# First loads on a second queue, tables loaded by hand and another order of ScalarE's work in a decoder layer

## The edit

Five edits, all of order and place; what is computed stays the same.

1. Loads: the first block of projection weights and the first input (in two halves of 512 columns, with semaphores `x_first` and `x_in`) are issued by ScalarE behind `colv`, no longer by SyncE. `rows`, `real` and `posi` are issued by ScalarE behind the third step's `uh`; the small exponential that waited for them moves from the third step to the seventh.
2. First step: `uh` is made in halves, and TensorE takes the first half (4 matmuls), then the second. The warm-up has four parts (6, 14, 6, 3), the last two behind the waits for the weights and the modulation. `angles()` moves on VectorE from ahead of the eight steps to behind the K/V weights.
3. ScalarE's tables are loaded by hand, eight of them where ten were loaded automatically.
4. C tiles: VectorE convolves the second C tile right behind the first, ahead of the last `kv_copy`; ScalarE applies both silus and loads the next table ahead of the last chunk's squares, and rounds a block (`MID0 + NSPLIT + 4`) ahead of the softplus.
5. `decays` move from behind the rounding of a block to ahead of it, and the silu table is loaded right behind `segment_exp` and ahead of `query_latent_high`.

```diff
             def first_inputs(k):
+                if k == 0:
+                    return
                 weights(k)
...
             act.dma_start(colv[:], colv_in).then_inc(cols_in, 16)
-            act.dma_start(rows[:], rows_in[0].partition_broadcast(P)).then_inc(const_in, 16)
-            act.dma_start(real[:], real_in).then_inc(const_in, 16)
-            act.dma_start(posi[:], pos_in_d).then_inc(const_in, 16)
+            act.preload_act_table_set("natural_log_exp_and_others")
+            act.dma_start(raw_of(0), weight_source(0)).then_inc(w_in[0], 16)
+            act.dma_start(xin[:, 0, 0:HB], xt_in[0, :, 0:HB]).then_inc(x_first, 16)
+            act.dma_start(xin[:, 0, HB:S], xt_in[0, :, HB:S]).then_inc(x_in[0], 16)
...
                 if k == 2:
+                    act.dma_start(rows[:], rows_in[0].partition_broadcast(P)).then_inc(const_in, 16)
+                    act.dma_start(real[:], real_in).then_inc(const_in, 16)
+                    act.dma_start(posi[:], pos_in_d).then_inc(const_in, 16)
+                if k == 6:
                     act.wait_ge(const_in, 48)
                     act.activation(nega, nega, ACT.Exp).then_inc(nega_ready, 1)
...
             c_copy(1)
+            c_silu_of(0)
+            c_silu_of(1)
+            act.preload_act_table_set("natural_log_exp_and_others")
             kv_squares(7)
+            high(MID0 + NSPLIT + 4)
...
-            after(AT_X[2, 1] - 1, decays)
-            for g in range(2):
-                after(AT_X[2, 1] - 1, c_silu_of, g)
+            before(AT_X[2, 1] - 1, decays)
...
             after(AT_X[3, 0], keep_state, 0)
+            after(AT_X[3, 0], table, "silu_and_others")
             after(AT_X[3, 0], silu, 4)
...
+            after(AT_X[6, 1] - 1, table, "natural_log_exp_and_others")
             after(AT_X[6, 1] - 1, segment_exp)
+            after(AT_X[6, 1] - 1, table, "silu_and_others")
...
             scale_bias()
-            angles()
             for k in range(KT):
                 modulation(k)
...
             dve.wait_ge(u_hi, KT)
+            angles()
...
             c_conv_of(0)
+            c_conv_of(1)
             kv_copy(7)
...
             ins.then_inc(kr_ready, 1)
-            c_conv_of(1)
```

52 lines of the change are left out of this document (43 added, 9 removed).

## The computation

```python
mod = c @ w_ada + b_ada
shift, scale, gate = mod[:, :D_MODEL], mod[:, D_MODEL:2 * D_MODEL], mod[:, 2 * D_MODEL:]
u = x * (1.0 + scale[:, None, :]) + shift[:, None, :]
proj = u @ w_in
q_lat, kv_lat, z_attn, xbc, dt_raw, z_ssm = split_last(proj, IN_SPLITS)
o_attn = mla_branch(q_lat, kv_lat, positions, ...) * jax.nn.silu(z_attn)
o_ssm = ssd_branch(xbc, dt_raw, z_ssm, ...)
mixed = jnp.concatenate([o_attn, o_ssm], axis=-1) @ w_out
return layer_norm(DEEPNORM_ALPHA * x + gate[:, None, :] * mixed, ln_g, ln_b)
```

## Where the time went without the edit

| | before |
|---|---|
| runs | 354.69, 353.53, 352.93 us; median 353.53 |
| profiled execution | 353.85 us, span of its slowest core 352.1 us (1.75 us lie outside the span) |
| spans of the eight cores | 345.7 to 352.1 us |
| TensorE busy, 1764 matmuls | 320.3 us, 91% |
| VectorE busy | 215.6 us, 61% |
| ScalarE busy | 161.6 us, 46% |
| GpSimd busy | 139.2 us, 40% |

### Its profile

The page is one execution under the profiler, slowest core; times in us unless marked ns, Lnnn a source line. Parts: engine busy times, 40 slices in busy tenths (PEclk is TensorE's granted clock), DMA queues, the critical chain, the costliest instruction groups (busy, mean ns, idle before and its releaser), DMA issues.

```text
span 352.1 us, 4741 instructions; the slowest of 8 cores (345.7 to 352.1 us)
## 1 busy us (share of the span) xinstructions
PE 320.3 (91%) x1764; PEld 276.0 (78%) x1764; DVE 215.6 (61%) x361; ACT 161.6 (46%) x276; POOL 139.2 (40%) x118
## 2 busy tenths in 40 slices
PE   7189999999997979999999998899999989999990
PEld 5068888999995868788888877788888969898850
DVE  1399888799559953249532205397696435362946
ACT  2043235861443461544444555665373343655540
POOL 1000000422227665769686646642420241647422
PEclk9769999999998989999999999999999999999997
DMA  4999997111032424334443443365385083535401
GB/s 95 297 320 316 325 313 261 33 45 47 0 99 87 144 66 116 94 90 119 133 136 118 122 119 97 115 207 209 123 262 186 5 313 102 185 114 199 160 0 60
DMA packets 22086, 51.32 MB, mean 146 GB/s; under 512 B 2992, under 2 KB 4144, under 8 KB 21808
## 3 DMA queue, kind: packets, MB, share of 16 engines
q1 hardware_dynamic: 20192, 45.69, 42.7%
q10 hardware_dynamic: 1872, 5.33, 4.7%
HBM read 50.49 MB, written 0.52 MB: 145 GB/s over the span
## 4 chain that ended last, share of the span: by engine, by line
PE 74%; DMA 7%; ACT 6%; DVE 5%; POOL 3%; issue 3%; ACTq 0%; POOLq 0%; DVEq 0%
PE banks L502 16%; PE banks L504 16%; PE banks L503 16%; PE banks L524 5%; PE banks L530 4%; PE banks L531 4%; DMA posi<-pos 3%; PE banks L658 3%; POOL wl L462 2%; ACT wh L922 2%; PE banks L643 2%; DMA raw<-w_out 2%; DMA raw<-w_xbc 2%; PE banks L742 1%; PE banks L823 1%
## 5 line engine op out<-in xcount | busy, mean ns | idle before, releaser
L462 POOL TENSOR_TENSOR wl<-raw,wh 128x512 fp32r<-128x512 f32 (+1 forms) x81 | 107.5, 1344 | 177.1 <-ACT wh L922 177.1
L922 ACT ACTIVATE wh<-raw 128x512 fp32r<-128x512 f32 (+1 forms) x91 | 54.6, 619 | 96.5 <-PE banks L504 33.9
L502 PE MATMUL banks<-uh,wh 128*128 128x512 f32 (+1 forms) x112 | 43.6, 389 | 3.0 <-POOL wl L462 2.8
L504 PE MATMUL banks<-uh,wl 128*128 128x512 f32 (+1 forms) x112 | 42.7, 382 | 0.0
L503 PE MATMUL banks<-ul,wh 128*128 128x512 f32 (+1 forms) x112 | 42.6, 380 | 0.0
L1345 DVE SCALAR_TENSOR_TENSOR cx<-banks,colv_sb,cx 128x1023 f32<-128x1023 f32 (+2 forms) x21 | 26.9, 1282 | 0.7
L502 PEld LDWEIGHTS banks<-uh,wh 128*128 128x128 f32 x112 | 21.5, 192 | 7.2 <-POOL wl L462 3.1
L524 PE MATMUL banks<-uh,wh 128*128 128x512 f32 x64 | 17.6, 421 | 9.5 <-ACT uh L935 9.5
L530 PE MATMUL banks<-ul,wh 128*128 128x512 f32 x64 | 25.1, 392 | 0.0
L531 PE MATMUL banks<-uh,wl 128*128 128x512 f32 x64 | 24.9, 389 | 0.0
L504 PEld LDWEIGHTS banks<-uh,wl 128*128 128x128 f32 x112 | 21.4, 191 | 4.0
(11 more groups left out here) (260 smaller groups left out, 751.4 us busy)
## 6 DMA issues: line engine op xcount, KB each, us to landing
raw<-w_z SPq DMA_DIRECT2D x32, 256.0 KB, 2.8
wada<-w_ada_rows SPq DMA_DIRECT2D x7, 1024.0 KB, 13.7
raw<-w_out SPq DMA_DIRECT2D x18, 256.0 KB, 4.2
xin<-xt SPq DMA_DIRECT2D x8, 512.0 KB, 14.5
raw<-w_xbc SPq DMA_DIRECT2D x16, 256.0 KB, 2.7
wgate<-w_gate ACTq DMA_DIRECT2D x8, 512.0 KB, 5.5
more<-w_out SPq DMA_DIRECT2D x14, 256.0 KB, 4.8
raw<-w_qb SPq DMA_DIRECT2D x9, 256.0 KB, 2.9
```

The costliest lines, as they stand in the source:

```text
L462: pool.tensor_tensor(lo, raw_of(b), hi.bitcast(F32), ALU.subtract).then_inc(w_split, 1)
L502: pe.matmul(dst, ah, bh, start=start, stop=False)
L504: return pe.matmul(dst, al, bh, start=False, stop=stop)
L922: act.activation(split_to(b)[0], raw_of(b), ACT.Copy).then_inc(w_hi, 1)
```

## Forecast, written ahead of the run

The prediction took TensorE to bound the kernel, with only a few stops able to pay. It summed 353.85 - 2.0 - 0.8 - 1.3 + 0.2 + 0.7 = 350.65 and predicted 350.6 us, range 347.5 to 354.0.

## Timing with the edit

The kernel now needs 1.4% less time.

The changed kernel took 348.68, 347.00 and 350.04 us (a fourth run, 380.28, had one die at a clock of 0.82 and is left out of the comparison); the kernel before took 353.53 in the median. The ratio is 0.9855, with a 95% interval of 0.9809 to 0.9900: faster by 1.5%, 5.1 us. The profiled execution took 348.68 us with a span of 346.9. The median of the three is 348.68. The time came about in another way than forecast, in part at the first of the four places and almost wholly at the other three.

The account below looks back on a forecast made before the run.

Parts of the forecast that it names:

- the four places: TensorE's stops at the start, at 108, at 128, and at 212 and 223 us; only these can pay.
- The start, first matmul: TensorE's first real matmul comes at 14.6 us, 14.2 at the earliest, instead of 19.28: 4.7 us earlier.
- The start, the stream: In the loop, loads bind an earlier TensorE: groups 5.6 to 5.8 us apart, and angles fall into VectorE's wait, -1.3 us.
- the 0.7 us of an earlier stream: At the start, the load stream runs 0.7 us earlier, between bounds of 2.4 earlier and 0.5 later.
- rival (a): At the start, the stream begins well: start -3.7 us, time 348.9 us; chance 0.19.
- -2.0: Whole gain at the start in us, between -3.7 and +0.5.
- The gap at 108 us: TensorE's 2.76 us wait at the second C tile: the next matmul comes at 107.3 instead of 108.13, -0.8 us.
- I leave the low clock that follows in place: Behind 108 us TensorE still stops over 2 us, so the low clock stays; a stretch of it costs 1.4 us.
- The gap at 128 us: Ahead of X tile 3, ScalarE rounds a block earlier; the 1.91 us gap nearly goes, -1.3 us, bounds 0 and -2.1.
- The gaps at 212 and 223 us: Moved silu table: +1.28 us at 212.50, the 1.09 wait at 223.37 goes; +0.2 net, +0.7 for a falling clock.
- Rival (b): GpSimd slows the convolution ahead of the last K/V chunk and the clock falls at 212 us: 352.55 us; chance 0.23.
- Rival (c): Small loads land late and hold up the eighth step's weights on ScalarE; landing at 60 us gives 356.15; chance 0.06.

Follow-up runs that it names:

- keys_later: The changed kernel with VectorE turning the keys behind the first segment sums instead of ahead of the first X weights; ratio 0.9757 to the kernel before.
- copies_first: The changed kernel with GpSimd waiting for VectorE's 16 products, keys turned later, and ScalarE copying X tiles 0 and 1 ahead of the roundings; ratio 0.9752.
- order_only: The changed kernel with the start of the kernel before; ratio 0.9891 to the kernel before.
- pool_waits: The changed kernel with GpSimd waiting ahead of its second low part until VectorE's 16 segment-weight products are done; ratio 0.9733 to the kernel before.
- one_queue: The changed kernel with first projection weights and first input halves issued by SyncE again, small loads still late; 345.60 to 353.25 us, no ratio.

## Afterwards

### Why the prediction came out right, and which steps failed

- **What bounds the kernel:** TensorE with four places to gain at, and the time did move at these four. A fifth, the wait for `ktl`, was not seen: the rows of before have 0.28 us there.
- **The start, first matmul:** said 14.2 at the earliest and 14.6, was 13.61. The step that failed is the landing of the modulation weights, taken over from before as 12.3: they landed at 10.34, and the second reduction started at 10.70. That the added warm-up lies in idle time failed too, by some 0.7 us: the first half of `uh` was done at 12.84, and TensorE went from its warm-up straight to 13.61. As said, the first matmul is not the gain.
- **The start, the stream:** that it binds held: TensorE waits for `uh`, 2.8 us in the loop in the mean. But the waits did not come evenly, as groups 5.6 to 5.8 us apart; on six of eight cores a single wait of 0.8 to 3.4 us stands at 38 to 40 us, right behind the dip of the stream, and the rest are short. The term that failed is the 0.7 us of an earlier stream. Its two bounds were put as alternatives, and both mechanisms came, one against the other: 6 x (0.92 - 0.72) = 1.2 us of the engines were won from 4 to 10 us, as rival (a) says, and 8 x (0.99 - 0.86) = 1.0 us lost again from 26 to 34, where "the small loads now go into the full stretch". The low clock behind the first matmul, some 0.9 us before and gone after, was put at nothing. The angles went as said: VectorE's part ends at 60.62 on core 5 and the first convolution starts at 61.53, 0.9 us for 1.0, both earlier than forecast. So -2.0 lies near the 2.7 of the two executions, and nearer to the 2 us of all, by terms that the sum did not have: luck.
- **The gap at 108 us:** the sum came out: from the end of the copy to TensorE 6.5 us were forecast and 95.76 to 102.25 is 6.49; VectorE's five operations took 2.36, forecast 2.4, but by luck in its parts: the two small ones took 1.19 where 0.6 were said, the three multiply-adds 1.13 where 1.76 were. The step that failed is "I leave the low clock that follows in place": the copy also came some 1.2 us nearer to the start of the K/V products (35.8 us behind it before, 34.6 after), the gap closed to 0.56 where 2 were expected, and the clock stayed at 1.00. The place gave 2.1 instead of 0.8, and the clock it left alone gave more in the next stretch.
- **The gap at 128 us:** "the gap nearly goes" failed: 2.27 us. What was late next was VectorE, not only the copy behind the load; both stood there, one behind the other, as `keys_later` and `copies_first` show. Both gaps of the place together fell by 0.3 us in the mean, not by 1.3. The stretch still gave 2.0, for it began without the low clock of the second place.
- **The gaps at 212 and 223 us:** +0.2 and +0.7 for the clock were forecast. `order_only` shows a wait of 2.2 to 2.95 us on its cores 0 to 5, and the clock behind it fell on five of its eight cores, so there the forecast held in its mechanism. With the start changed as well the wait was 1.33 and the clock did not fall. The prediction had named a wait of 1.6 as the sign that it misread this place; it had not, but that the start would shorten the wait it did not see, and why it does is open. The stretch to the sixth state product cost 0.5, and the next gave back 1.0 on cores that don't lose.
- **What came in its place:** 4.5 us on cores 2, 5 and 7 for the series on VectorE and the low clock behind it. Rival (b) named this mechanism, VectorE held up by GpSimd and then a clock that falls, but at the C tile, where the small operations cost 0.6 us more and the multiply-adds as much less. Rival (c) did not happen: the small loads had landed by 36.6 us on core 5 and were needed near 54.5.

So the nearness of the forecast is luck: a stall that it had not seen took most of what its terms, and a clock that it had left out, gave beyond their size. By the mean of the cores the gain is 5.4 us; with no core losing, as in `pool_waits` or `one_queue`, it is 7.5.

### What to carry to other kernels

Where several engines are late at one place, removing the last of them shows the next; name it from the rows of each engine in that stretch before a gain is put on it, and look whether the engine that is late next waits behind something that it could be moved ahead of. A series of VectorE and a block of GpSimd that meet within a microsecond or two are a draw decided by small shifts upstream; a wait that keeps them apart made that stretch the same on every core. Small loads among large ones lowered the share of the DMA engines here wherever they were issued, and moving them out of the first microseconds brought the first matmul forward and moved the dip to where they went; a second queue for the large loads brought nothing.

### What the runs showed of the hardware that was not expected

- GpSimd that asks for its block during a series of VectorE products gets it either at once (1.3 to 1.5 us for the block, and the series takes 6.3 to 6.4 us instead of 4.3) or is held until the series is over (2.5 to 3.9 us for the block, and the series takes 4.3); asked earlier than 1.5 us after the first product it always got in, later than 1.8 us never.
- Some loads of 256 KiB take 3.3 to 4.5 us where most take 2.7, and two of them are the same ones in the order of the queue on most of the eight cores, at other places after the change of the start.
- Three small loads lower the share of the DMA engines while they are under way among large ones: a mean of 0.72 to 0.77 from 4 to 10 us in the kernels that issue them at the start, against 0.92 to 0.95 in the others, and of 0.83 to 0.91 from 26 to 34 us in the kernels that issue them at about 24 us, against 0.99 to 1.00.
- The length of TensorE's wait alone does not tell whether the granted clock falls. In the changed kernel on core 5 it stayed at 1.00 behind 0.56 and 1.33 us and fell behind 2.27 (0.68 from 122 to 126 us) and 2.71, and behind 2.13 us at the third place it fell on core 7 and stayed on core 2; but in `order_only`, in the window behind the wait for `xw`, it stayed at 1.00 on core 0 behind 2.95 us and fell on core 1 behind 2.77. The two windows, core 0 first:

```profile
208.00:216.00 8.00, 7.56 (x42) 6.62 (x43) 4.42 (x5) 4.57 (x8) 4.91 (x5) 1.00 0.39 105
...
207.00:215.00 8.00, 8.00 (x38) 7.14 (x38) 4.78 (x5) 4.32 (x7) 5.06 (x4) 0.79 0.47 131
```

In `order_only` it fell behind the wait for `xw` on five cores and stayed on three; the half that the prediction took for such a fall was a guess, and a close one.
